# Splitting one quarter's modulation products between two places in the first dense step of a one-core kernel

**Profiler page.** How to read it: one execution, slowest core, us unless ns; L and a number is a source line. 1 busy time by engine, 2 the same in 40 slices (tenths; PEclk the granted TensorE clock), 3 DMA queues, 4 the chain that set the end, 5 groups by cost and what they waited for, 6 DMA issues and landing times.

```text
span 1784.5 us, 26294 instructions
## 1 busy us (share of the span) xinstructions
PE 1752.2 (98%) x9851; PEld 1491.8 (84%) x9851; DVE 1167.6 (65%) x1544; ACT 845.7 (47%) x1236; POOL 85.3 (5%) x160
## 2 busy tenths in 40 slices
PE   7999999999999999999999999899999999999998
PEld 5778788787688888888888888899889987879987
DVE  4867767676377688644357667666675795775555
ACT  5334333342456423333346557666565546554454
POOL 3010001100000110000000000000001000000000
PEclk9999999999999999999999999999999999999999
DMA  9644545545265476432333222466556554546563
GB/s 327 232 141 157 168 148 175 160 140 170 88 236 189 133 233 184 125 105 73 116 94 95 83 76 95 149 188 188 188 166 193 169 157 151 191 142 204 182 192 126
DMA packets 155406, 282.39 MB, mean 158 GB/s; under 512 B 12923, under 2 KB 86771, under 8 KB 155184
## 3 DMA queue, kind: packets, MB, share of 16 engines
q1 hardware_dynamic: 138672, 223.69, 39.4%
q0 software_dynamic: 16640, 57.42, 10.7%
HBM read 276.83 MB, written 4.23 MB: 157 GB/s over the span
## 4 chain that ended last, share of the span: by engine, by line
PE 92%; DVE 3%; ACT 2%; SPq 1%; issue 1%; DMA 0%; DVEq 0%; ACTq 0%
PE ps L627 28%; PE ps L629 28%; PE ps L628 28%; PE ps L948 1%; PE ps L955 1%; PE ps L1255 1%; SPq L534 1%; PE ps L1234 1%; PE ps L905 1%; DVE wl L2643 1%; DMA arena<-in_ada_w 0%; PE ps L776 0%; PE ps L979 0%; ACT wh L1732 0%; PE ps L1528 0%
## 5 line engine op out<-in xcount | busy, mean ns | idle before, releaser
L2643 DVE TENSOR_TENSOR wl<-raw,wh 128x1024 fp32r<-128x1024 f32 (+1 forms) x381 | 445.5, 1180 | 351.7 <-ACT wh L1732 349.8
L1732 ACT ACTIVATE wh<-raw 128x1024 fp32r<-128x1024 f32 (+2 forms) x377 | 384.7, 1026 | 575.9 <-PE ps L629 563.7
L627 PE MATMUL ps<-uh,wh 128*128 128x256 f32 (+1 forms) x1360 | 435.5, 320 | 5.2 <-DVE spare L2665 4.4
L628 PE MATMUL ps<-ul,wh 128*128 128x256 f32 (+1 forms) x1360 | 432.4, 318 | 0.0
L629 PE MATMUL ps<-uh,wl 128*128 128x256 f32 (+1 forms) x1360 | 432.3, 318 | 0.0
L627 PE MATMUL ps<-wh,uh 128*128 128x512 f32 (+1 forms) x772 | 289.6, 375 | 1.2 <-ACT arena L2441 1.1
L628 PE MATMUL ps<-wl,uh 128*128 128x512 f32 (+1 forms) x772 | 282.3, 366 | 0.0
L629 PE MATMUL ps<-wh,ul 128*128 128x512 f32 (+1 forms) x772 | 282.1, 365 | 0.0
L627 PEld LDWEIGHTS ps<-uh,wh 128*128 128x128 f32 x1360 | 259.1, 191 | 27.1 <-issue 8.3
L629 PEld LDWEIGHTS ps<-uh,wl 128*128 128x128 f32 x1360 | 259.2, 191 | 17.3
L628 PEld LDWEIGHTS ps<-ul,wh 128*128 128x128 f32 x1360 | 259.3, 191 | 16.8
(11 more groups left out here) (374 smaller groups left out, 1641.8 us busy)
## 6 DMA issues: line engine op xcount, KB each, us to landing
raw<-in_ffn_w_up SPq DMA_DIRECT2D x176, 256.0 KB
arena<-in_ada_w POOLq DMA_DIRECT2D x80, 512.0 KB, 4.2
raw<-in_w_in SPq DMA_DIRECT2D x60, 512.0 KB
raw<-in_ret_w_in SPq DMA_DIRECT2D x48, 512.0 KB
raw<-in_ffn_w_down SPq DMA_DIRECT2D x40, 512.0 KB
raw<-in_ret_w_out SPq DMA_DIRECT2D x32, 512.0 KB
raw<-in_w_up SPq DMA_DIRECT2D x32, 512.0 KB
raw<-in_w_down SPq DMA_DIRECT2D x32, 512.0 KB
```

Of the source, the lines that this page charges most:

```text
L627: pe.matmul(o, lh, rh, start=first, stop=False)
L628: pe.matmul(o, lh, rl, start=False, stop=False)
L1732: T.mark(act.activation(wh[:, j, 0:size], raw[:, j, 0:size], ACT.Copy), hi_done)
L2643: T.mark(vec.tensor_tensor(wl[:, j, 0:size], raw[:, j, 0:size], wh[:, j, 0:size], ALU.subtract), lo_done)
```

**Starting point.**

- median of 3 runs: 1786.2 us
- the three runs: 1786.2, 1783.2, 1791.1 us
- span of the profiled execution: 1784.5 us
- time around that span, median less span: 1.7 us
- TensorE (PE) busy: 1752.2 us, 98% of the span
- VectorE / ScalarE busy: 1167.6 / 845.7 us
- share of TensorE in the chain that ended last: 92%
- mean granted TensorE clock: 0.998

**Task.**

```python
def ada_mod(cvec, w, b):
    m = jax.nn.silu(cvec) @ w + b
    return jnp.split(m[:, None, :], 6, axis=-1)

shm, scm, gm, shf, scf, gf = ada_mod(c, ada_w[l], ada_b[l])
cshm, cscm, cgm, cshf, cscf, cgf = ada_mod(c_ctx[None, :], ada_w[l], ada_b[l])
ux = modulate(rms_norm(h_x, norm_g[l, 0]), shm, scm)
uc = modulate(rms_norm(h_c, norm_g[l, 0]), cshm, cscm)
p = u @ w_in                      # retention_mixer: q, k, v and two gates
```

**Modification.** In quarter 0 only, the four pieces of quarter 1's modulation product no longer stand together behind group (0, 0, 0): two stay there, and two go behind group (0, 0, 3), three groups later. The turn of quarter 1 moves from behind group (0, 0, 1) to behind group (0, 1, 1). Quarters 1 and 2 keep their order. No instruction is added or taken away.

```diff
@@ -859,9 +859,12 @@
             pe.wait_ge(xt_act, 2)
             for j, z, i in dense_first(main):
                 if (z, i) == (0, 0) and j < 3:
-                    for u in range(SLOTS):
+                    for u in range(2 if j == 0 else SLOTS):
                         first_ada(j + 1, u)
-                elif (z, i) == (0, 1) and j < 3:
+                elif (j, z, i) == (0, 0, 3):
+                    for u in range(2, SLOTS):
+                        first_ada(1, u)
+                elif (j, z, i) == (0, 1, 1) or (z, i) == (0, 1) and j in (1, 2):
                     first_turn(j + 1)
                 elif (z, i) == (1, 0) and j in (1, 2):
                     turn_rows(2 + j, 88, 2)
```

**Outcome.** About level: a run takes 0.16% more time than it did.

| | before | changed |
|---|---|---|
| median | 1786.16 us (22 runs, 1783.2 to 1791.1) | 1788.97 us (22 runs, 1786.85 to 1790.55) |
| span of the profiled execution | 1784.5 us | 1787.0 us (its own time 1788.96) |
| TensorE's wait before quarter 1 | none | 2.43 us |

The ratio is 1.0016, 95% interval 1.001 to 1.0021: +2.8 us. That is inside the range and within 0.5%, so by the bound of the prediction "no change"; with 22 runs a side it is nevertheless a real loss, and it is two and a half times the +1.1 that was forecast.

The account below looks back on a forecast made before the run. TensorE was taken to bound the kernel, with DVE's turn-to-`ul` chain setting quarter 1: start 1.00 us later plus about 0.08 after idleness, +1.1 on the median of 1786.2, giving 1787.3 us. Range: +0.4 on the lowest run, 1783.6, to 1791.8.

Parts of the forecast that it names:

- the bound of the prediction: Whole kernel: a difference under about 9 us (0.5%) cannot be told from none by a measurement.
- What bounds, and that nothing later absorbs a shift: Whole span: TensorE is 92% of the chain that ended last; no later wait swallows a shift from the start.
- The waits are covered, the turn is late, DVE's chain sets quarter 1: First dense step: weight waits gone, turn 1.29 us later, quarter 1 waits for `ul`, 1.00 later, after 2.6 us idle.
- The price of a group: TensorE, first dense step: one dense group behind another takes 0.71 us.
- The sum of +1.1: Quarter 1's start: 1.00 us later, plus about 0.08 for a first matmul behind an idle stretch.
- The estimate of +2.7: Modulation products at the skill's 109 ns per matmul: two halves of 1.75 us each, sum +2.7 us.
- the starting point: Modulation products of quarter 0: the stretch is rebuilt from 23.00 us, where nothing has changed yet.
- The rival of the clock's fall: New idle stretch before quarter 1: TensorE's clock falls, costing 1.5 us, +2.6 in all, 1788.8 us; chance 0.38.
- Faster: Quarter 1's start: TensorE's own queue sets it and the covered waits are kept, -1.6 us, 1784.6; chance 0.07.
- slower by six falls: Idle stretches of the whole program: six additional clock falls at 1.5 us each, +10 us, 1796; chance 0.03.

Follow-up runs that it names:

- the run with the early filler: Changed kernel plus five filler matmuls around the first two modulation pieces at 11 to 14 us; 1790.48 us, ratio 1.0019 against before.
- the first version with spread pieces: Kernel before with piece three behind group (0, 0, 1), four behind (0, 0, 2), turn behind (0, 0, 3), no early filler; 1786.49 us, ratio 1.0001.
- the filler in the gap alone: Changed kernel plus eight filler matmuls in the new gap ahead of quarter 1's first matmul; 1788.14 us, ratio 1.0009 against before.
- its copy: The kernel before, unchanged, timed again against itself; 1786.81 us, ratio 1.0001.

**Why the prediction was right, and where it was not.**

- **What bounds, and that nothing later absorbs a shift:** right to 0.01 us as far as the wait at 1131 (1098.89 and 1098.90). Behind it the shift is kept as well, but falls of the clock add steps of some 1.4 us in some executions, which the prediction priced (1.5) and put only at the new gap.
- **The waits are covered, the turn is late, DVE's chain sets quarter 1:** right. Turn to the first matmul of quarter 1 34.73 - 30.27 = 4.46 (forecast 33.18 - 28.72 = 4.46), gap 2.43 (2.6), DVE's idleness 4.34 (4.2). The price of a group, 0.70 measured by an experiment that moved just one, was 0.71.
- **The sum of +1.1:** right for what it describes. The way from the first dense matmul to quarter 1 grew by 11.22 - 10.08 = 1.14, and the undisturbed group of the run with the early filler is at +1.1 to +1.4. The estimate of +2.7 by the Trainium skill, "TensorE: Matmul & The Clock Gate", section "Back-to-back issue gap", is near the measured total, but by accident: this trace does not agree with its 109 ns a matmul, since 16 products took 1.00 us, not 1.75.
- **The term that failed** is the starting point: "I rebuild the stretch from 23.00, where nothing has changed yet." The working took 23.00 as fixed. It isn't: it was 24.40 and 24.69 in the two profiles of the changed kernel. I had asked what happens when the weights land late or early, and not what happens when TensorE itself comes late. Before, pieces three and four are bound to a landing near 25.5 to 26.0, so its start can slip without moving the turn; the changed kernel reaches them after they have landed, and passes on all of it. That this holds is shown for 0.5 us (8.97 against 11.20). That the order of before swallows nearly all of a late rise is an estimate: with its products starting at 24.40, three pieces of 8 x 0.058 would bring TensorE to the fourth at 25.8. By its issue and its time to landing, that piece landed at 24.2, 26.2, 26.0 and 26.4 us in the four executions with a late rise, and at 25.5 to 26.2 in the other ten, so the rise does not move it; with the constant 6.13 us behind it, quarter 1 would start at 31.9 to 32.6, at most 0.4 later than the 32.18 of before. None of the four profiles with before's order caught a late rise.
- **The rival of the clock's fall** had the right size for the result (1788.8 against 1788.97) and the wrong place: in the changed kernel's two profiles the clock did not fall at the gap. The mechanism is real all the same. It showed in two of the experiments, at 1.7 and 2.9 us where 1.5 was forecast, and no run with the gap filled lay near +4.6. The Trainium skill, "TensorE: Matmul & The Clock Gate", section "HAM oscillation — how this bites in real kernels", tells of a kernel that falls to half clock at each of its waits, which are some 3 to 5 us long. These traces agree, and go further: a gap of 2.42 us was followed by a fall in two of the five profiles that have it.
- **Faster, and slower by six falls:** neither came. What stays open is how often the changed kernel has the late rise and how often the fall. Its 22 runs are 3 at 1786.85 to 1787.51, 16 at 1788.44 to 1789.54 and 3 at 1790.05 to 1790.55; neither of the two, the late rise, and the fall would make such a pattern, but so would none, one and two later falls, or a mixture, and only a profiled run shows which it is. The attribution to the late rise is therefore shown for the two profiled executions and not for the median. One group of runs speaks against a late rise in most executions: the first version with spread pieces passes a late start on (quarter 1 at 33.50 in its profile), yet eight of its twelve runs lie at 1786.01 to 1786.70, where an early rise puts it. The late rise stood in four of the ten profiles without the early filler (both of the changed kernel, the filler in the gap alone, and the first version with spread pieces) and in none of the four with it; what decides it is open.

**What to carry to other kernels.**

A stall that waits for a transfer may be the absorber of everything ahead of it: before filling it, look at what would be late next, and put the moved result's consumer, not the engine's idle time, at the head of the sum. Work that feeds a chain on another engine costs its full distance as soon as the slack (here 0.3 us) is used, so each dense group in front of the turn cost 0.70 us. And of several short stalls and one long one with the same sum, the short ones were safer here for TensorE's clock: no fall at this place in the nine profiles whose longest gap there was 0.4 to 1.7 us, two in the five with a gap of 2.42.

**What the runs showed that I had not expected.**

- The rise of TensorE's clock at the start varies between executions of one program: before the pieces at 11.6 us, between 11.60 and 13.04, or behind the transposes at 17 us. The late one puts the start of the dense step at 23.1 to 23.8 instead of 22.1 to 22.2 us.
- A fall after a gap of 2.4 us can last for 33 to 40 us as well as for 36 to 39, and cost 2.9 instead of 1.7 us. It fell in the stretch in which TensorE does the 32-row products (3.64 us for what takes 1.93).
- Gaps of 2.42 us at the same place did and did not lead to a fall: two profiles and three. That this happens in one and the same kernel is only suggested, by the five runs and six of the changed kernel with the early filler, 3.2 us apart.
- A fall need not cost anything. At 1131 us before had a fall (clock 0.50 in 1131 to 1134) and its copy had none (1.00), and the next long wait ends 8.14 us later in both (1139.21 - 1131.07 and 1138.99 - 1130.85): that stretch is filled by DVE's work, not by TensorE's.
